# A transformer kernel: last values' projection behind the first scores, rotations without TensorE, some matmuls with the identity as transposes

**Trace summary.** One profiled execution on the slowest core, in us unless ns is written; L12 is line 12 of the kernel. 1 busy time (PEld: TensorE's weight loads), 2 busy tenths in 40 slices (PEclk: granted clock), 3 DMA queues, 4 the chain that ended last, 5 costly groups with the idle time before them and its releaser, 6 DMA issues.

```text
span 2465.2 us, 37427 instructions
## 1 busy us (share of the span) xinstructions
PE 2370.0 (96%) x14791; PEld 1986.9 (81%) x14791; DVE 1545.7 (63%) x2602; ACT 1028.4 (42%) x1955; POOL 533.7 (22%) x380
## 2 busy tenths in 40 slices
PE   8988999999999999999999999999999999999998
PEld 6765767777788887679977899998876688889898
DVE  4757545553434336677467867975656786788774
ACT  3337542532222235563246433334435543654343
POOL 3005212320210212231014211023623200322021
PEclk9998999999999999999999999999999999999999
DMA  5231152354532311002300122223120024013332
GB/s 193 71 104 52 36 188 69 120 160 147 168 107 88 130 50 39 27 1 69 103 26 2 43 78 60 61 78 136 50 58 29 26 69 120 10 44 114 101 110 88
DMA packets 197168, 198.72 MB, mean 81 GB/s; under 512 B 15832, under 2 KB 189624, under 8 KB 196866
## 3 DMA queue, kind: packets, MB, share of 16 engines
q1 hardware_dynamic: 191106, 178.23, 23.4%
q10 hardware_dynamic: 5888, 18.09, 2.0%
HBM read 186.87 MB, written 9.44 MB: 80 GB/s over the span
## 4 chain that ended last, share of the span: by engine, by line
PE 83%; DVE 9%; ACT 4%; issue 3%; POOL 1%; SPq 0%; DMA 0%; ACTq 0%; DVEq 0%; POOLq 0%
PE PS L941 9%; PE PS L942 9%; PE PS L944 9%; PE PS L895 6%; PE PS L897 6%; PE PS L896 6%; PE PS L1063 5%; PE PS L1093 4%; PE PS L868 4%; PE PS L871 4%; PE PS L869 4%; PE PS L1077 3%; DVE WL L2447 1%; PE PS L1135 1%; DVE ST L2603 1%
## 5 line engine op out<-in xcount | busy, mean ns | idle before, releaser
L2447 DVE TENSOR_TENSOR WL<-WB,WH 128x2048 fp32r<-128x2048 f32 (+3 forms) x86 | 185.8, 2160 | 208.6 <-ACT WH L1692 199.2
L941 PE MATMUL PS<-HH,WH 128*128 128x512 f32 (+4 forms) x768 | 298.1, 388 | 4.4 <-DVE XTb L3019 1.5
L942 PE MATMUL PS<-HL,WH 128*128 128x512 f32 (+4 forms) x768 | 284.9, 377 | 0.0
L944 PE MATMUL PS<-HH,WL 128*128 128x512 f32 (+4 forms) x768 | 271.4, 377 | 0.0
L3576 POOL TENSOR_SCALAR SA<-SA,ST 128x768 f32<-128x768 f32 (+4 forms) x80 | 143.7, 1796 | 512.8 <-DVE ST L2615 512.8
L1708 ACT ACTIVATE WH<-WB 128x512 fp32r<-128x512 f32 x240 | 141.9, 624 | 148.5 <-DVE WB L2459 111.8
L1692 ACT ACTIVATE WH<-WB 128x2048 fp32r<-128x2048 f32 (+3 forms) x86 | 148.0, 1721 | 131.9 <-PE PS L944 67.4
L2472 DVE TENSOR_TENSOR WL<-WB,WH 128x512 fp32r<-128x512 f32 x240 | 182.6, 775 | 32.1 <-ACT WH L1708 32.0
L895 PE MATMUL PS<-SH,WH 128*128 128x384 f32 (+1 forms) x576 | 180.6, 314 | 1.2 <-DVE WB L2506 1.2
L941 PEld LDWEIGHTS PS<-HH,WH 128*128 128x128 f32 (+2 forms) x768 | 141.6, 184 | 48.4 <-issue 8.9
L897 PE MATMUL PS<-SH,WL 128*128 128x384 f32 (+1 forms) x576 | 180.0, 313 | 0.0
(11 more groups left out here) (461 smaller groups left out, 6056.3 us busy)
## 6 DMA issues: line engine op xcount, KB each, us to landing
WB<-in_w_in_dram SPq DMA_DIRECT2D x61, 1024.0 KB, 5.3
WB<-in_w_ff_dram SPq DMA_DIRECT2D x32, 1024.0 KB, 5.5
WB<-in_w_mod_dram SPq DMA_DIRECT2D x24, 1024.0 KB, 5.3
WB<-in_w_branch_dram SPq DMA_DIRECT2D x24, 512.0 KB, 3.4
WB<-in_w_o_dram SPq DMA_DIRECT2D x8, 1024.0 KB, 5.4
WB<-in_w_in_dram SPq DMA_DIRECT2D x14, 512.0 KB, 6.5
WB<-in_cmp_w_dram SPq DMA_DIRECT2D x4, 1024.0 KB, 5.6
WB<-in_w_mkv_dram SPq DMA_DIRECT2D x4, 1024.0 KB, 5.1
```

The source lines that it names most:

```text
L941: pe.matmul(D[0:m, d + o:d + o + w], h, xh[:, o:o + w], start=first, stop=False)
L942: pe.matmul(D[0:m, d + o:d + o + w], h, xl[:, o:o + w], start=False, stop=False)
L944: t = pe.matmul(D[0:m, d + o:d + o + w], lo, xh[:, o:o + w], start=False, stop=last)
L2447: dve.tensor_tensor(b.of(WL[i]), b.of(WB[b.n % NW]), b.of(WH[i]).bitcast(F32), ALU.subtract).then_inc(*done("wl", s))
```

**Starting point.**

| | before |
|---|---|
| time, median of 3 | 2468.96 us |
| profiled execution, its own time | 2467.05 us |
| its span | 2465.2 us |
| TensorE (PE) busy | 2370.0 us (96%) |
| TensorE weight loads (PEld) | 1986.9 us (81%) |
| VectorE (DVE) busy | 1545.7 us (63%) |
| ScalarE (ACT) busy | 1028.4 us (42%) |
| GpSimd (POOL) busy | 533.7 us (22%) |
| share of the chain that ended last | PE 83%, DVE 9%, ACT 4%, issue 3%, POOL 1% |
| mean granted clock of TensorE | 0.989 |

**Reference program.**

```python
def apply_rope(x, cos, sin):
    x1, x2 = jnp.split(x, 2, axis=-1)
    return jnp.concatenate([x1 * cos - x2 * sin, x2 * cos + x1 * sin], axis=-1)

# attention a: 8 query heads, 2 key heads, head size 64, window of 128, context, a sink
qa = apply_rope(qa_x.reshape(B, S, 8, 64), cos_a, sin_a)
ka = apply_rope(ka_x.reshape(B, S, 2, 64), cos_a, sin_a)
ya_x = window_attn_latent(qa, ka, va, kac, vac, sink)
...
# attention b: 8 heads, 64 columns without and 32 with rotation, latents of 384 and 256
qn_x, qr_x, kn_x, vb_x = mla_project(qlb_x, kvlb_x, g_qa, w_qb, g_kva, w_kvb)
qr_x = apply_rope(qr_x, cos_b, sin_b)
kr_x = apply_rope(krb_x[:, :, None, :], cos_b, sin_b)[:, :, 0]
yb_x = mla_attn_latent(qn_x, qr_x, kn_x, kr_x, vb_x, kn_c, krb_c, vb_c)
```

**Modification.**

- The matmuls with `rotA` and `rotB` of the queries and of attention a's keys are gone (the one for attention b's keys stays).
- In attention b the weights of a head's queries are laid out on 128 columns instead of 96: the last 32 repeat the head's rotated columns with their halves exchanged. The projection then writes both forms to PSUM, and VectorE multiplies the second with sines (signs in the table). ScalarE's and VectorE's split of these weights is three instructions instead of one.
- In attention a VectorE makes the product with sines from SBUF in four instructions of 32 partitions.
- The last group of values (b), and the values' tile of the linear (a), go into the attention's stream behind the scores of the first two units. In attention a the last query tile's rotation and low part go there too.
- Matmuls with the identity that spread factors are now transposes.

```diff
+    def copies(self, W, B):
+        if not self.turned:
+            return [(self.of(W), self.of(B))]
+        w = W[:, :, :].rearrange("p a b -> p (a b)")[:, 0:self.kt * 512].rearrange("p (a b) -> p a b", b=128)
+        b = self.of(B).rearrange("p k (h c) -> p (k h) c", c=96)
+        return [(w[:, :, 0:96], b), (w[:, :, 96:112], b[:, :, 80:96]), (w[:, :, 112:128], b[:, :, 64:80])]
...
 # TensorE, spread_columns (so too spread_between and the last gate)
-                    t = pe.matmul(P("norm", N)[:, c * 128:(c + 1) * 128], RS[:, rs[N], c:c + 1].to_broadcast([128, 128]), cm("ident"),
-                                  start=True, stop=True)
+                    t = pe.transpose(P("norm", N)[:, c * 128:(c + 1) * 128], RS[:, rs[N], c:c + 1].to_broadcast([128, 128]), cm("ident"))
...
 # TensorE, attention b
-                        D = slot(("qb", l, half, i), ("qbc", l, half, i))
+                        D = slot(("qb", l, half, i), ("qbc", l, half, i), ("rt", l, half, i))
-                            h, lo = wh[:, k, i * 96:(i + 1) * 96], wl[:, k, i * 96:(i + 1) * 96]
+                            h, lo = wh[:, k, i * 128:(i + 1) * 128], wl[:, k, i * 128:(i + 1) * 128]
...
-                        for i in (2 * p, 2 * p + 1):
-                            D = rope((half, i), ("rt", l, half, i))
-                            pe.wait_ge(*at("qbc", l, half, i))
-                            pe.matmul(D[0:96, 0:512], cm("rotB")[0:96, :], QB[0:96, i, 0:512], start=True, stop=True).then_inc(*done("rot", l, half, i))
-                    for g in range(2):
+                    def values_of(g):
...
-                    attend(att[f"b{l}{half}"])
+                    def last_values():
+                        yield
+                        values_of(1)
+                    values_of(0)
+                    attend(att[f"b{l}{half}"], last_values())
...
 # TensorE, attention a
-                def turn_tile(j):
...
                 def values():
+                    yield
+                    drain(tiles)
                     yield
                     to_tok(f"va{l}", 128, NT, ("va", l))
...
-                ps.order = [0, 1, 2, 3]
-                for i, _ in enumerate(linear(f"kq{l}", hx(NT), lambda j: nt if 0 < j < 5 else NT,
...
+                ps.order = [0, 1, 3, 2]
+                for _ in range(5):
+                    next(tiles)
+                ps.order = [3, 2]
+                next(tiles)
                 attend(att[f"a{l}"], values())
...
 # VectorE, attention b
+                    def turned_sines(i):
+                        key = (l, half, i)
+                        dve.wait_ge(*at("up", "q", *key))
+                        D = taken(("rope", *key), ("qr", *key))
+                        dve.tensor_tensor(D[64:96, 0:512], P("qb", *key)[96:128, 0:512], RPb[96:128, 1, :], ALU.mult).then_inc(*done("rt", *key))
...
 # VectorE, attention a
+                def rope_quarters(key, x, raw, out):
+                    dve.wait_ge(*at("rpa", l))
+                    dve.wait_ge(*at(*raw))
+                    D = taken(("rope", *key), out)
+                    for p in range(0, 128, 32):
+                        q = p + 32 if p % 64 == 0 else p - 32
+                        t = dve.tensor_tensor(D[p:p + 32, 0:512], x[q:q + 32, :], RPa[q:q + 32, 1, :], ALU.mult)
...
-                rope_a(3)
                 q_low(2)
-                q_low(3)
-                attend(att[f"a{l}"], quarters_a())
+                def last_heads():
+                    yield
+                    rope_a(3)
+                    q_low(3)
+                    yield
+                    yield from quarters_a()
+                attend(att[f"a{l}"], last_heads())
```

More of the change, by code:

```diff
@@ L112 @@
     flat: bool = False
+    turned: bool = False
     ring: str = ""
@@ L123, in of, with heads @@
         return W[:, 0:self.kt, 0:self.cols]
+    def copies(self, W, B):
[4 more added lines that the diff above has]
+        return [(w[:, :, 0:96], b), (w[:, :, 96:112], b[:, :, 80:96]), (w[:, :, 112:128], b[:, :, 64:80])]
+    def heads(self, W):
+        return W[:, :, :].rearrange("p a b -> p (a b)")[:, 0:self.kt * 512].rearrange("p (a b) -> p a b", b=512)
 @dataclass
@@ L209, in const_arrays @@
     add("upto", (p[:, None] <= p[None, :]).astype(np.float32))
[L210 to L213, removed]
     rb = np.zeros((128, 96))
@@ L240, in const_arrays @@
     a, b = angles(64), angles(32)
-    rope_a = np.stack([np.tile(f(a), (4, 1)) for f in (np.cos, np.sin)], axis=1).astype(np.float32)
-    rope_b = np.stack([np.tile(f(b), (2, 1)) for f in (np.cos, np.sin)], axis=1).astype(np.float32)
+    rope_a = np.stack([np.tile(np.cos(a), (4, 1)), np.tile(np.concatenate([np.sin(a), -np.sin(a)]), (2, 1))], axis=1).astype(np.float32)
+    rope_b = np.stack([np.tile(np.cos(b), (4, 1)), np.concatenate([np.sin(b), np.sin(b), -np.sin(b), np.sin(b)])], axis=1).astype(np.float32)
     return dict(cmain=main, cbf=low, csel=sel, crope_a=rope_a, crope_b=rope_b)
@@ L340, in weight_blocks @@
             add(Block(f"wqb{l}", half, 3, 384, True, lambda W, wqb=wqb: [
-                (flat(W)[:, 0:1152].rearrange("p (a b) -> p a b", b=384), wqb)], ("up", "q", l, half, 3), True))
+                (flat(W)[:, 0:1152].rearrange("p (a b) -> p a b", b=384), wqb)], ("up", "q", l, half, 3), True, True))
             add(Block(f"wkvb{l}", half, 4, 256, True, lambda W, wkv=wkv, half=half: [
@@ L499, in build @@
                 QB, KB, VB = sb("QB", 96, 4, NT, scope=sm), sb("KB", 96, 4, NT, scope=sm), sb("VB", 128, 6, 256, scope=sm)
-                RPb = sb("RPb", 96, 2, NX, scope=sm)
+                RPb = sb("RPb", 128, 2, NX, scope=sm)
                 with ExitStack() as sk:
@@ L1545, in tensor_program @@
                     b = of[f"wqb{l}"][half]
-                    wh, wl = (b.of(w) for w in whole(b))
+                    wh, wl = (b.heads(w) for w in whole(b))
                     for i in range(4):
-                        D = slot(("qb", l, half, i), ("qbc", l, half, i))
+                        D = slot(("qb", l, half, i), ("qbc", l, half, i), ("rt", l, half, i))
                         if (half, i) == (0, 1):
@@ L1553, in tensor_program @@
                                 pe.wait_ge(*at("qll", l, k))
-                            h, lo = wh[:, k, i * 96:(i + 1) * 96], wl[:, k, i * 96:(i + 1) * 96]
+                            h, lo = wh[:, k, i * 128:(i + 1) * 128], wl[:, k, i * 128:(i + 1) * 128]
                             for o, c in cols_of(nt):
-                                pe.matmul(D[0:96, o:o + c], h, QLh[:, k, o:o + c], start=k == 0, stop=False)
-                                pe.matmul(D[0:96, o:o + c], h, QLl[:, k, o:o + c], start=False, stop=False)
+                                pe.matmul(D[:, o:o + c], h, QLh[:, k, o:o + c], start=k == 0, stop=False)
+                                pe.matmul(D[:, o:o + c], h, QLl[:, k, o:o + c], start=False, stop=False)
                             for o, c in cols_of(nt):
-                                t = pe.matmul(D[0:96, o:o + c], lo, QLh[:, k, o:o + c], start=False, stop=k == 2)
+                                t = pe.matmul(D[:, o:o + c], lo, QLh[:, k, o:o + c], start=False, stop=k == 2)
                         t.then_inc(*done("up", "q", l, half, i))
@@ L1605, in tensor_program @@
                 merge(1)
-                def turn_tile(j):
[L1609 to L1612, removed]
+                tiles = linear(f"kq{l}", hx(NT), lambda j: nt if 0 < j < 5 else NT,
+                               lambda j: [("kar", l) if j == 0 else ("tokc", f"va{l}") if j == 5 else ("qar", l, j - 1)], pace=8)
                 def values():
                     yield
+                    drain(tiles)
+                    yield
                     to_tok(f"va{l}", 128, NT, ("va", l))
-                    for _ in range(3):
-                        yield
+                    yield
+                    yield
                     pe.wait_ge(*at("va", l))
-                ps.order = [0, 1, 2, 3]
-                for i, _ in enumerate(linear(f"kq{l}", hx(NT), lambda j: nt if 0 < j < 5 else NT,
-                                             lambda j: [("kar", l) if j == 0 else ("tokc", f"va{l}") if j == 5 else ("qar", l, j - 1)], pace=4)):
-                    if i % 2 and i > 1:
-                        turn_tile(i // 2 - 1)
+                ps.order = [0, 1, 3, 2]
[3 more added lines that the diff above has]
+                next(tiles)
                 attend(att[f"a{l}"], values())
@@ L1652, in tensor_program @@
             for j in range(8):
-                t = pe.matmul(D[:, j * 128:(j + 1) * 128], GM[:, 1, 1, j, 0:1].to_broadcast([128, 128]), cm("ident"), start=True, stop=True)
+                t = pe.transpose(D[:, j * 128:(j + 1) * 128], GM[:, 1, 1, j, 0:1].to_broadcast([128, 128]), cm("ident"))
             t.then_inc(*done("tr", "gp"))
@@ L1691, in split_hi @@
                 act.wait_ge(*at(f"w{b.n % NW}", b.n))
```

(50 more changed lines are left out.)

**Forecast.** It took TensorE to bound the kernel where the change acts: 22 (rotation matmuls) + 8 (transposes) + 6 (attention starts) - 2 (VectorE, layer 1) = 34 us, 2469 - 34 = 2435 us; 2425 to 2448 us in 8 of 10 cases.

**After the run.** About level: a run takes 0.43% more time than it did.

| | before | after |
|---|---|---|
| time, median | 2466.76 us (5 runs, 2462.7 to 2470.64) | 2478.19 us (5 runs, 2475.52 to 2481.46) |
| ratio after / before, 95% interval | | 1.0043 (1.0029 to 1.0056) |
| profiled execution / its span | 2467.05 / 2465.2 us | 2481.46 / 2479.7 us |
| TensorE busy | 2370.0 us | 2356.4 us |
| VectorE busy | 1545.7 us | 1571.2 us |

The kernel became slower by 0.43% (the ratio's 95% interval lies wholly above 1), where 1.4% faster was forecast. In the profiles TensorE's busy time fell by 13.6 us and the rest of the span, in which it does nothing, rose from 95.2 to 123.3 us, by 28.1 us; the difference is the 14.5 us that the span grew.

A forecast was written before the change was run, and what follows sets the result against it.

The forecast's parts named there:

- What leaves TensorE's stream shortens the time nearly one for one.: Whole kernel: TensorE, busy 96% of the span, bounds it where the change acts, so work removed there shortens the time.
- the 9 us foreseen: Spreading matmuls, 19.2 us on TensorE: as transposes about half goes, 9 us; 8 us counted with similar lines.
- 13 us or so of removed matmuls: Rotation matmuls cost 15.0 us in attention b and 10.2 us in attention a; 22 of these 25.2 us were counted.
- PSUM tiles held by later reads: Attention b: VectorE's later reads hold PSUM tiles and stall the projections; named only for the slower case, given 2%.
- the way to the other side: VectorE limits before both attentions a, PSUM tiles stall b: 21 us and as much again, near 2477 us; slower 2%.
- take off 2 us: Layer 1, VectorE busy 19.06 of 24 us: its longer rotations cost 2 us of the gain.
- the 21 us: Attention a: ten rotations take 2.07 us more each on VectorE, 21 us in all, most of it hidden.
- the 8.70 us of one such wait: VectorE's wait for the rotation matmul in one row, which goes away and helps hide its longer rotations.
- The gain at the attentions' start: Four attentions b and two a: projections fill TensorE's waits for softmax, 1.18 us in one row; some 6 us back.
- 8 us of transposes: Matmuls that spread factors become transposes: 8 us counted as gain.

**Why the prediction was wrong.**

It forecast 2435 us, 34 us faster; measured were 2478.19 us, 11.4 us slower than before (ratio 1.0043). The main cause: TensorE now waits for VectorE in both attentions, and these waits, with the low clock behind them, cost more than what left TensorE's stream gave. In attention b a PSUM tile of query projections is now freed by VectorE's product with sines, which stood behind a split of weights; TensorE waited 19.7 us in four halves and then ran at about half clock for some us each time. With that product moved ahead of the split, and nothing else, the kernel took 2460.98 us, 17.2 us less (14.6 us by the ratios). In attention a VectorE got more work, ahead of the attention and within its first units, than it had time for; with attention a put back wholly the kernel took 2465.01 us, 13.2 us less (10.9 us by the ratios). With both, 2453.42 us.

- **"What leaves TensorE's stream shortens the time nearly one for one."** This is the step that failed. It held for the content: the 25.2 us of rotation matmuls are gone from the profile and the spreading of norms fell from 19.2 to 11.0 us, near the 9 us foreseen. It did not hold for the time, because an engine that is busy 24 of 24 us has no wait to show, and yet could have one just beneath: here, what was taken out, and the work that went to VectorE for it, laid one bare. TensorE's busy time fell by 13.6 us, its time without work rose by 28.1 us.
- **Attention b: no cost was put in the sum.** The text counted 13 us or so of removed matmuls and named "PSUM tiles held by later reads" only as the way to the other side. It was the case. The diff showed it: one more condition on the tile, and on VectorE the reader placed behind two splits. In the trace before, the split just ahead of it ended at 946.0 us (start 944.64 us, 1.36 us) and TensorE's first key projection began at 942.55 us; the difference, 3.4 us in a half, was there to be read. Measured were 4.5 to 5.3 us a half, with a split that takes 1.0 us longer, and some 3 us more at the low clock behind the first of them.
- **Attention a: the term "take off 2 us" was mis-sized.** Each rotation does take 2.07 us more on VectorE (four products of 0.68 us for one of 0.69 us). The text took most of the 21 us as hidden, since VectorE's wait for the matmul goes, and took the 8.70 us of one such wait as its sign. That wait is layer 0's; in the 24 us before layer 1's attention a there was one such wait, of 2.9 us. There VectorE was busy 19.06 of 24 us, so the 8 us more of the four rotations ahead of the scores could not fit into 5 us of rest, and the fifth, moved behind them, met the values' tile and the softmax there. With the rotations on VectorE but the order as before the kernel took 2472.97 us, 8.0 us more than with attention a as before, while 8.6 us of matmuls stayed away: some 17 us of the 21 were on the path (8.0 + 8.6, an estimate that takes the matmuls' 8.6 us as won in full), not 2.
- **The gain at the attentions' start: half right.** In attention b the wait of 1.18 us before the third scores went, as said. In attention a none was won on balance: TensorE waited 4.9 us (layer 0) and 5.5 us (layer 1) for the values' tile behind the first scores, and 2.2 us more for its second copy. With ScalarE's order exchanged so that this tile is copied first, the time was 2475.63 us (ratio 1.0035, the changed kernel 1.0043), and the wait had moved to the second copy, 7.0 us; with the last head's rotation and low part ahead of the attention, as in the kernel before, it was 2478.82 us, and the wait, 8.4 us in layer 1, was for the softmax. In each order something waits for the same VectorE.
- **The clock was left out.** Behind each long wait the granted clock was low: 0.52 in the 4 us behind the first half's wait, 0.50 in 8 us of attention a of layer 1. The mean over the run fell from 0.989 to 0.977. That is a large part of how at least 33.4 us less work (25.2 + 8.2) became only 13.6 us less busy time. Not all of it lies behind these waits: over the first 450 us, the first block, the mean was 0.96 before and 0.94 after, and 0.94 or 0.95 in the profiles of the six variants that were run. Whether the change did that is open; the stage up to 924 us took no longer for it (-0.5 us).
- **The other side was named rightly.** The text's strongest way to the other side, VectorE as the limit before both attentions a and PSUM tiles held in b, came with 2477 us. The text gave it 2%; VectorE's lateness to the tile in b and its rest in the stretch before a, worked out beforehand, would have spoken for it. That 2477 us is within 2 us of the measured time is in part luck: it adds 42 us of losses to the forecast, and undoing the two losses won 25 us. The rest is gains that did not come: with both undone the kernel took 2453.42 us, 13.2 us under the kernel before, where the forecast's terms for what was then left (13 us of matmuls, 8 us of transposes, 4 of the 6 us at the attentions' start) add up to 25 us. Some 8 us of waits for PSUM tiles in attention b were still there.

The Trainium skill, "VectorE: DVE Perf Modes", in its section on why `tensor_reduce` can't reduce along the partitions, describes each of the 128 partition lanes as a pipeline of its own. The trace agrees: a product of 32 partitions by 512 took 0.68 us, one of 128 by 512 0.69 us. So a product that is cut by partitions into four costs four times as much.

**What to carry to other kernels.**

When work moves from the limiting engine to another, the sum needs two more terms: how late the new owner comes to it in its own program order, and who is kept from a buffer until then. Both can be read before the change: find the instruction ahead of the new reader and compare its end with the start of the next user of the buffer. And compare the added work with the rest of that engine in that stage, not over the whole span: VectorE was busy 63% of the span and 79% of the stage that mattered.

**What was not expected of the hardware.**

- Six transposes issue in half the time of six float32 matmuls of the same 128 columns: from the first to the next instruction 0.65 us (929.99 to 930.64) against 1.33 us (930.49 to 931.82), one record each instead of two.
- After a wait of about 5 us the lower clock lasted for about 6 us of full work (946.84 to 952.74 us, instructions at nearly twice their usual distance), so a wait of 5.3 us cost about 3 us more than itself. In this place the kernel before had no wait and a granted clock of 1.00.
